# Bidirectional encoder layer: two feed-forward pieces per step beside the memory norm, the attention band as a TensorE bias, another opening order, and the second tile's attention inside the first tile

**Profile.** How to read it: one execution, slowest core, us unless ns; L and a number is a source line. 1 busy time by engine, 2 the same in 40 slices (tenths; PEclk the granted TensorE clock), 3 DMA queues, 4 the chain that set the end, 5 groups by cost and what they waited for, 6 DMA issues and landing times.

```text
span 2764.8 us, 39916 instructions; the slowest of 8 cores (2743.7 to 2764.8 us)
## 1 busy us (share of the span) xinstructions
PE 2367.8 (86%) x12217; PEld 1099.6 (40%) x12448; DVE 1573.7 (57%) x2458; ACT 1334.2 (48%) x2281; POOL 69.1 (2%) x188
## 2 busy tenths in 40 slices
PE   2789886778698989998999899989998999799996
PEld 1345442333343444343444343434343434343443
DVE  1878776535654665556455645574557455745351
ACT  2666664324635452645264526453645264536231
POOL 0000000000001000000000000000000000000000
PEclk9999997788899999999999999999999999999998
DMA  8556649585476755445544554455445544454453
GB/s 196 131 149 143 160 110 207 123 206 154 107 198 169 189 167 184 129 133 151 179 135 133 150 184 128 130 150 183 132 132 150 178 133 133 128 177 119 123 154 99
DMA packets 161947, 417.19 MB, mean 151 GB/s; under 512 B 25296, under 2 KB 48592, under 8 KB 159568
## 3 DMA queue, kind: packets, MB, share of 16 engines
q1 hardware_dynamic: 149936, 373.13, 45.3%
q0 software_dynamic: 11808, 41.49, 10.0%
HBM read 378.98 MB, written 77.07 MB: 165 GB/s over the span
## 4 chain that ended last, share of the span: by engine, by line
PE 64%; DVE 15%; issue 9%; ACT 6%; DMA 4%; SPq 0%; DVEq 0%; ACTq 0%; POOL 0%; POOLq 0%
PE ps L485 56%; DVE sb_BQ L1238 2%; ACT L841 2%; PE ps L692 2%; DVE sb_nT L1214 2%; DVE sb_W L1307 1%; DVE sb_h L1214 1%; PE ps L494 1%; DMA sb_mring<-wall 1%; DVE sb_MT L1223 1%; DMA obscr<-sb_MT 1%; DVE sb_MT L1226 1%; DVE sb_X L1389 1%; DMA sb_rsF<-pos 1%; DMA sb_mring<-wscr 1%
## 5 line engine op out<-in xcount | busy, mean ns | idle before, releaser
L485 PE MATMUL ps<-sb_nF,sb_fring 128*128 128x512 bf16 x2753 | 665.8, 392 | 12.8 <-DMA sb_fring<-wscr 4.7
L485 PE MATMUL ps<-sb_nT,sb_mring 128*128 128x512 bf16 x2263 | 539.3, 390 | 49.4 <-DVE sb_nT L1214 33.7
L485 PEld LDWEIGHTS ps<-sb_nF,sb_fring 128*128 128x128 bf16 x2816 | 279.4, 100 | 350.0 <-issue 45.4
L485 PEld LDWEIGHTS ps<-sb_nT,sb_mring 128*128 128x128 bf16 x2304 | 227.9, 100 | 334.2 <-issue 79.6
L485 PE MATMUL ps<-sb_act,sb_fring 128*128 128x512 bf16 x1373 | 326.9, 387 | 6.8 <-POOL sb_act L1710 4.4
L841 ACT ACT_TABLE_LOAD x164 | 210.4, 1283 | 37.0 <-PE ps L494 32.8
L1499 DVE TENSOR_TENSOR sb_act<-sb_cv,ps 128x510 bf16<-128x510 f32 x176 | 120.1, 683 | 180.3 <-ACT sb_cv L1130 138.5
L485 PEld LDWEIGHTS ps<-sb_act,sb_fring 128*128 128x128 bf16 x1408 | 138.3, 99 | 166.8 <-issue 18.8
L1019 ACT ACTIVATE sb_PT<-ps 128x512 bf16<-128x512 f32 (+1 forms) x192 | 100.9, 585 | 140.4 <-PE ps L679 138.3
L877 ACT CAST sb_S<-sb_W 128x512 bf16<-128x512 f32 x128 | 79.0, 617 | 167.7 <-DVE sb_W L1307 159.9
L1130 ACT ACTIVATE sb_cv<-sb_cv 128x510 f32<-128x510 f32 x176 | 111.9, 636 | 84.8 <-DVE sb_cv L1490 84.0
(11 more groups left out here) (186 smaller groups left out, 2983.6 us busy)
## 6 DMA issues: line engine op xcount, KB each, us to landing
sb_mring<-wscr SPq DMA_DIRECT2D x154, 512.0 KB, 4.0
sb_fring<-wscr SPq DMA_DIRECT2D x154, 512.0 KB, 3.8
sb_fring<-wscr SPq DMA_DIRECT2D x112, 352.0 KB, 3.1
sb_mring<-gvscr SPq DMA_DIRECT2D x64, 512.0 KB, 4.6
sb_h<-x SPq DMA_DIRECT2D x28, 1024.0 KB, 10.9
sb_fring<-wall POOLq DMA_DIRECT2D x38, 512.0 KB, 8.6
out<-sb_h SPq DMA_DIRECT2D x14, 1024.0 KB, 9.2
sb_mring<-wall POOLq DMA_DIRECT2D x22, 512.0 KB, 11.0
```

The source lines that it names most:

```text
L485: ins = pe.matmul(ps, wt[:, o:o + 128], rhs(k), start=start and k == 0, stop=stop and k == nk - 1)
```

**Starting point.**

| what | value |
|---|---|
| time, median of 3 runs | 2775.73 us (2767.14 to 3082.49) |
| profiled execution, its own time | 2765.79 us |
| span of the profile, slowest core | 2764.8 us (cores 2743.7 to 2764.8) |
| TensorE matmuls busy | 2367.8 us, 86% |
| VectorE busy | 1573.7 us, 57% |
| ScalarE busy | 1334.2 us, 48% |
| first matmul begins | 41.5 us |
| position load, on the chain of waits | from 8.1 to 32.3 us |
| TensorE clock granted, mean of this core | 0.935 |

**Reference program.**

```python
n = rms_norm(h, norm_mix)
q_r, fz_f, fz_b, i_r, g_r, q_a, k_a, v_a, gate_r, gate_a = split(n @ w_in)
# a) recurrence, 4 heads of 128, chunks of 64, forward and backward, summed
o = gla(silu(q_r), fz_f, i_r) + gla_reversed(silu(q_r), fz_b, i_r)
y_rec = (head_norm(o) * silu(g_r)) @ w_br_rec
# b) attention, 8 query heads and 2 key heads of 64, partial rotary
valid = (abs(qi - kj) <= 128) & (kj >= 0) & (kj < S)
s = where(valid, (q @ k.T) * 64 ** -0.5, -inf)
p = exp(s); p = p / (p.sum() + exp(sink))
y_att = (p @ v) @ w_br_att
h = h + (sigmoid(gate_r) * y_rec + sigmoid(gate_a) * y_att) @ w_mix_out
n = rms_norm(h, norm_mem)                    # memory attention, 256 tokens, 4 heads
h = h + softmax(n @ w_q @ k_mem.T / 16) @ v_mem @ w_o
n = rms_norm(h, norm_ffn)
u, g = split(n @ w_up)                       # 2 x 2816
h = h + (silu(conv3(g)) * u) @ w_down
out = rms_norm(h, final_norm)
```

**Patch.**

- `mix` is split into `amix` (projections, attention, recurrence: 38 pieces) and `bmix` (the other 64). `amix(1)` runs inside the last 37 pieces of `bmix(0)`, and `up(0)` wholly inside `bmix(1)`. To make room, tile 0 keeps its merged branches, its probabilities, gate values and memory-norm output in other buffers (`act_`, `cv`, `nF`), and the weight order of the ring follows the first use.
- In tiles 2 to 7, 14 of the 48 `up` pieces go two to a step into the seven steps from B0 + 32 on, where the memory norm stands, and 22 instead of 36 are spread over the steps from B0 + 18 on.
- The band is a bias of 0 or -30000, brought into the scores' PSUM bank by one matmul with the identity (128x128, 512 columns) ahead of the score matmuls, for each of 24 banks in a tile. VectorE's mask multiplication is gone.
- Opening: x of the last tile is loaded ahead of positions, memory and the other x; GpSimd starts its loads before its memsets; angles, sines and gate constants come behind the first norm.

```diff
-def weave(NT, norm, back, gates, scan, prep, mix, up, down):
+def weave(NT, norm, back, gates, scan, prep, amix, bmix, up, down):
 
     prepare = prep()
     for _ in norm(NT - 1):
@@ -249,22 +250,18 @@
         if t:
             others.append((norm(t - 1), spread(N_N, N_P, 2, N_P)))
         together(back(t), *others)
-    first = mix(0)
+    first = amix(0)
     together(scan(0), (first, spread(N_A1, N_S, 1, N_S)))
-    downs = {}
-    for t in range(NT):
-        if t == 0:
-            for _ in first:
-                pass
-            continue
-        others = []
-        if t > 1:
-            others.append((downs[t - 2], spread(N_D - EARLY_D, N_M, 8, 27)))
-        if t:
-            others.append((up(t - 1), [a + b for a, b in zip(spread(24, N_M, 6, B0), spread(24, N_M, B0 + 18, B0 + 52))] if t == 1 else [a + b for a, b in zip(spread(12, N_M, 27, B0), spread(N_U - 12, N_M, B0 + 18, B0 + 52))]))
-            downs[t - 1] = down(t - 1)
-            others.append((downs[t - 1], spread(EARLY_D, N_M, B0 + 56, N_M)))
-        together(mix(t), *others)
+    for _ in first:
+        pass
+    together(bmix(0), (amix(1), spread(B0, N_B, 27, N_B)))
+    downs = {0: down(0)}
+    together(bmix(1), (up(0), spread(N_U, N_B, 3, 54)), (downs[0], spread(EARLY_D, N_B, 58, N_B)))
+    for t in range(2, NT):
+        downs[t - 1] = down(t - 1)
+        together(itertools.chain(amix(t), bmix(t)), (downs[t - 2], spread(N_D - EARLY_D, N_M, 8, 27)),
+                 (up(t - 1), [a + b for a, b in zip([x + y for x, y in zip(spread(12, N_M, 27, B0), spread(14, N_M, B0 + 32, B0 + 39))], spread(N_U - 26, N_M, B0 + 18, B0 + 54))]),
+                 (downs[t - 1], spread(EARLY_D, N_M, B0 + 56, N_M)))
     for _ in downs[NT - 2]:
...
     MG = flat(BQ[:]).bitcast(BF16)[:, 0:8 * T].rearrange("p (k t) -> p k t", k=8)
+    MG0, PM0 = act_[:, 0:8, :], act_[:, 8:16, :]
     PM = flat(KK[:]).bitcast(BF16).rearrange("p (k t) -> p k t", k=8)
     GST = (flat(PT[:])[:, 0:SLOT], flat(cv[:]).bitcast(BF16)[:, 0:SLOT])
     TH = [LF[:, 0, :], LF[:, 1, :], LF[:, 2, :], LF[:, 3, :], MT[:, 0, :], MT[:, 1, :]]
+    TH0 = [flat(act_[:, 16 + 2 * i:18 + 2 * i, :]).bitcast(F32) for i in range(3)] + [cv[:, i, :] for i in range(3)]
+    mg = lambda t: MG if t else MG0
+    pm = lambda t: PM if t else PM0
+    th = lambda t: TH if t else TH0
+    nM = lambda t: nT if t else nF
+    rdm = lambda t, hd: MT[:, hd % 2, :] if t else cv[:, hd % 2, :]
...
+    def first_use(t, name):
+        if name in A_FIRST:
+            return place[("amix", (t,), A_FIRST[name])]
+        return place[("bmix", (t,), B_FIRST[name])]
+
+    m_plan = sorted(((t, n) for t in range(NT) for n in M_ITEMS), key=lambda item: first_use(*item))
...
+                pe_w.wait_ge(*of("bias"))
+                for s in range(2):
+                    pe.matmul(ps[s][:, :], cs("ident"), cs("band", p * T, (p + 1) * T), start=True, stop=False, skip_group_check=True)
                 for w, a, b, col in packs(t, NT, p):
                     for s in range(2):
                         ins = pe.matmul(ps[s][:, col:col + (b - a) * 128], KTw[64 * s:64 * s + 64, w * 128:(w + 1) * 128],
-                                        X[64 * s:64 * s + 64, OA + j, a * 128:b * 128], start=True, stop=True)
+                                        X[64 * s:64 * s + 64, OA + j, a * 128:b * 128], start=False, stop=True, skip_group_check=True)
...
-                    pe_w.wait_ge(*of("ptm", t, i, s))
+                    pe_w.wait_ge(*of("pt", t, i, s))
...
+        def constants():
+            table(SILU)
+            act_w.wait_ge(*of("gate", "smd"))
+            act.activation(sm[:, 16:24], sm[:, 32:40], AF.Tanh, scale=0.5).then_inc(*sig("lb"))
+            for i in range(2):
+                act_w.wait_ge(*of("ang", i))
+                act.activation(cv[:, i, 0:256], LF[:, i, 0:256], AF.Sin).then_inc(*sig("trig", i))
+            act.activation(cv[:, 2, 0:256], LF[:, 1, 0:256], AF.Sin, scale=-1.0).then_inc(*sig("trig", 2))
+            table(EXPLN)
+            act_w.wait_ge(*of("par"))
+            act.activation(sm[:, 24:32], pr("sink"), AF.Exp).then_inc(*sig("sink"))
+            act_w.wait_ge(*of("gate", "sm3"))
+            act_w.wait_ge(*of("sink"))
...
+            if t == NT - 1:
+                constants()
...
+            dve_w.wait_ge(*of("con"))
+            dve.tensor_scalar(cs("band"), cs("band"), -1.0, 30000.0, ALU.add, ALU.mult).then_inc(*sig("bias"))
...
-            def masked(i):
-                a = 128 if (i % 3 == 1 and t == 0) or (i % 3 == 2 and t == NT - 1) else 0
-                for s in range(2):
-                    p = PT[:, 2 * (i % 3) + s, a:T]
-                    dve_w.wait_ge(*of("pt", t, i, s))
-                    dve.tensor_tensor(p, p, cs("band", (i % 3) * T + a, (i % 3 + 1) * T), ALU.mult).then_inc(*sig("ptm", t, i, s))
...
                 if t:
                     dve_w.wait_ge(*of("dn", t - 1, 7, 1))
                 else:
-                    dve_w.wait_ge(*of("qr", 0, 3))
+                    dve_w.wait_ge(*of("vo", 0, 7))
...
+            elif n >= 2:
+                pool_w.wait_ge(*of("prep", "VO", 3, 1, 1))
             else:
-                pool_w.wait_ge(*of("prep", "VO", 3, 1, 1))
-                pool_w.wait_ge(*of("qr", 1, 3))
+                pool_w.wait_ge(*of("fz", 1, 0, 0))
                 pool_w.wait_ge(*of("ntst", 1))
             off, L = widx[m_plan[n][1]]
-            pool.dma_start(out=mring[:, n % NSLOT, 0:L], in_=wall_d[:, off:off + L]).then_inc(*dma(f"pring{n % NSLOT}", "m", n))
...
-                if n == 14 and t == 0:
+                if n == 1 and t == 0:
...
+        pool.dma_start(out=con[:], in_=con_d).then_inc(*dma("con"))
+        for i, (name, n) in enumerate(wall_names()[0]):
+            off = widx[name][0]
+            pool.dma_start(out=wb_home[name], in_=wall_d[:, off:off + n]).then_inc(*dma(f"wb{i}"))
         pool.memset(sm[:, 40:41], EPS).then_inc(*sig("eps"))
...
-            sp_w.wait_ge(*of("ms2", t - 1, 3, 1))
+            sp_w.wait_ge(*(of("ms2", t - 1, 3, 1) if t > 1 else of("gt", 0, 7, 1)))
...
+        sp.dma_start(out=par[:], in_=par_d).then_inc(*dma("par"))
         load_x(NT - 1)
-        sp.dma_start(out=par[:], in_=par_d).then_inc(*dma("par"))
+        sp_w.wait_ge(*of("con"))
         for f in range(8):
             sp.dma_start(out=ib[16 * f:16 * f + 16, :], in_=pos_d.rearrange("o (s c) -> (o s) c", c=256)).then_inc(*dma("pos"))
+        sp_w.wait_ge(*of("wb0"))
+        load_x(NT - 2)
         sp.dma_start(out=memT, in_=mem_d.rearrange("(k p) m -> p k m", p=128)).then_inc(*dma("memld"))
-        load_x(NT - 2)
         sp_w.wait_ge(*of("trig", 2))
```

More of the change, by code:

```diff
@@ L410, in emit @@
     P_ITEMS = [f"{n}{i}" for n in ("wk", "wv", "wqT", "wo") for i in range(4)]
-    m_plan = [(t, n) for t in range(NT) for n in M_ITEMS]
     f_plan = [("p", n) for n in P_ITEMS] + [(t, n) for t in range(NT) for n in F_ITEMS]
-    cast_m = lambda n: n < len(m_plan) and m_plan[n][0] == 0 and m_plan[n][1][0] not in "GV"
+    cast_m = lambda n: 0 <= n < len(m_plan) and m_plan[n][0] == 0 and m_plan[n][1][0] not in "GV"
+    cast_sem = lambda n: f"wb{n}" if n < 2 else f"pring{n % NSLOT}"
     cast_f = lambda n: n < len(f_plan) and f_plan[n][0] == 0
     pe_w, act_w, dve_w, pool_w, sp_w = (Waiter(e) for e in (nc.tensor, nc.scalar, nc.vector, nc.gpsimd, nc.sync))
+    A_FIRST = {f"{n}{i}": 4 * m + 2 * i for m, n in enumerate(("fz", "gr", "q")) for i in range(2)}
+    B_FIRST, a_ends, b_ends = {}, set(range(1, N_A1, 2)), set()
+    merged = {}
+    for n, (kind, j, side) in enumerate(MERGE):
+        name = f"g{j}" if kind == "g" else f"y{j // 2}"
+        B_FIRST.setdefault(name, n)
+        merged[name] = n
+    b_ends.update(merged.values())
+    for i in range(4):
+        for name, n in (("wout", 25), ("G", 39), ("VO", 51)):
+            B_FIRST[f"{name}{i}"] = n + 2 * i
+            b_ends.add(n + 2 * i + 1)
     place = {}
@@ L426, in counted @@
         return pieces
-    weave(NT, counted("norm", N_N), counted("back", N_P), counted("gates", N_G), counted("scan", N_S), counted("prep", N_PREP), counted("mix", N_M), counted("up", N_U), counted("down", N_D))
+    weave(NT, counted("norm", N_N), counted("back", N_P), counted("gates", N_G), counted("scan", N_S), counted("prep", N_PREP), counted("amix", B0), counted("bmix", N_B), counted("up", N_U), counted("down", N_D))
     here = [None]
@@ L477, in weights @@
             cast = cast_m(n) if kind == "m" else cast_f(n) or plan[n][0] == "p"
-            pe_w.wait_ge(*(of(f"pring{n % NSLOT}", kind, n) if cast else of(f"{kind}ring{n % NSLOT}", n)))
+            pe_w.wait_ge(*(of(cast_sem(n) if kind == "m" else f"pring{n % NSLOT}", kind, n) if cast else of(f"{kind}ring{n % NSLOT}", n)))
             at[kind] += 1
@@ L708, in mix, with bmix @@
                 yield
+        def bmix(t):
+            m_rhs = lambda k: nM(t)[:, k, :]
             item = {}
@@ L1051, in mix @@
```

(103 more changed lines are left out.)

49 lines of the change are left out of this document (29 added, 20 removed).

**Effect.** Faster: a run takes 1.6% less time than it did.

The changed kernel takes 2727.1 us (median of 4 runs, 2726.05 to 2729.91). Its ratio to the kernel before is 0.9842 (95% interval 0.9813 to 0.9871): 1.6% faster, about 44 us. In some executions of every version the cores of one die have a lower granted clock than the others and end later; the ratio leaves such executions out, and where an experiment met little else, its cores 0 to 3 are compared, over the executions in which these four were not slowed. For the changed kernel the median span of cores 0 to 3 was 2713.5 to 2719.2 us in its four runs (in the middle 2716.3). For the kernel before, measured again beside the experiments, it was 2751.1 to 2757.0 us in twelve runs.

The account below looks back on a forecast made before the run. TensorE was taken to bound the kernel, busy 2368 of 2765 us. Terms of 18 + 25 + 20 + 20 = 83 us less, from about 2771, gave 2688 us; predicted 2690 us, range 2645 to 2745.

Parts of the forecast that it names:

- First two tiles: From 400 to 600 us, the second tile's attention fills the first tile's norms and softmax, where TensorE idles 65 us: 25 us less.
- The fear that the cast loads would hold up the denser feed-forward: First tile's feed-forward casts, squeezed beside one half tile, delay TensorE; DMA share already 0.82 from 500 to 600 us.
- Memory norm: In tiles 2 to 7, fourteen feed-forward pieces (27 us) cover TensorE's 44.9 us wait at the norm: 20 us less.
- Band: VectorE loses 73.2 us of masking, TensorE gains 192 matmuls (46 us), 65 us of waits go: net 20 us less.
- 65 us of waits would go: TensorE's waits at L1389 (45.3 us), L1383 (31.5 us) and similar smaller ones come from VectorE being late; 65 us vanish.
- The rival in the forecast: L1389 waits are the recurrence's own chain and stay, bias matmuls paid nearly in full: near 2765 us; no separate chance given.
- Opening: First 40 us: position load, angles and sines move behind the first norm, so TensorE starts sooner: 15 to 20 us less.
- the 7.4 MB: Data already moving in the first 40 us at 185 GB/s, given as the reason for estimating only 15 to 20 us less.
- the 397 us: TensorE's idle time over the whole kernel before, the only time the change was said to be able to win from.

**Why the prediction was right on the main gain and wrong in three of its four terms.**

The forecast was 2690 us, 83 us less than about 2771, in four terms; measured were 2727 us and 44 us less. The time lies in the range, but faster by over 2% was given 0.75 and it was 1.6%. The main cause of the measured gain is the new order of the first two tiles: with that order alone undone the median span of cores 0 to 3 was 2744.2 to 2748.9 us, against 2713.5 to 2719.2 us for the changed kernel and 2751.1 to 2757.0 us for the kernel before. That the time fell into the range is in part luck, since three terms gave nothing or almost nothing and 9 us came that no term had.

- **First two tiles, forecast 25 us less: right, and under-sized.** The stretch from the first tile's recurrence to the second tile's memory attention fell from 393.8 to 362.6 us. Before, the first tile's gates, norms and memory attention ran alone, with TensorE busy 101 of 122 us; now the second tile's attention runs beside them, and the first tile's feed-forward beside dense work. The forecast counted idle time only. Undoing the order showed 22.8 us of idle time and 14.7 us of busy time: over the same stretch TensorE's granted clock was 0.94 in place of 0.90, so nearly the same matmuls took less. The Trainium skill, "TensorE: Matmul & The Clock Gate", part 1, says that "the default state is throttled, and activity releases the throttle"; this trace agrees, with 94% busy at 0.97 in the densest window against 84% busy at 0.91 in the second tile with the order undone. One detail missed: the wait at the first tile's memory norm, which the attention was to fill, stayed (8.5 us before, 9.0 after). The fear that the cast loads would hold up the denser feed-forward did not come true: at a DMA share of 0.85 no wait of TensorE beside it ended at a load.
- **Memory norm, forecast 20 us less: it gave nothing.** The mechanism was seen rightly, the wait at the memory norm fell from 19.4 to 0 us in tiles 2 to 7. But the 14 pieces were not new work: they were taken from the steps around the memory attention, and there the wait for the probabilities rose from 17.2 to 43.1 us. With the even spread put back both waits returned to 19.4 and 17.2 us, and the median span of cores 0 to 3 was 2714.8 us, the same time. The failed step is to have priced the place that was filled and not the place that was emptied.
- **Band, forecast 20 us less: it gave nothing.** The matmuls were priced nearly rightly: 46 us forecast, and with the mask back TensorE was busy 39 us less. The step that failed is that 65 us of waits would go. In tiles 2 to 7, 30.6 us went and 31.1 us of matmuls came, and with the mask back on VectorE the median span of cores 0 to 3 was 2715.0 to 2723.0 us, the same time within 3 us. The wait of the recurrence's matmuls for VectorE's normalised outputs (36.3 us before, 29.3 after) was blamed on the mask. With neither mask nor bias it is 39.0 us. The rival in the forecast, that this wait stays, had the right mechanism, but it let the matmuls be paid nearly in full. What does make VectorE late there is read from the order of its work (recurrence, feed-forward, normalisation) and not shown by a run. Leaving the bias out of the changed kernel, with no mask in its place, was worth about 17 us, and the mask costs the same within 3 us: much less than the 41.5 us of TensorE or the 73.2 us of VectorE that they occupy.
- **Opening, forecast 15 to 20 us less: nothing that is shown.** That the positions and sines stood ahead of the first norm was right. The step that failed is that x would be there without them: its first half was squared at 12 to 20 us, its second only at 32 to 40 us, and the first projection began at 46.8 us in place of 51.9. The forecast had even named the 7.4 MB that move in these 40 us, and still took 15 to 20 us off. Those 5 us were lost in the backward sweep, which ended at 401.5 us in place of 401.7; where is not shown. With the opening alone undone the median span of cores 0 to 3 was 3 us longer, within the scatter. With GpSimd's later weight loads held until x had landed, x was complete at 22 to 24 us and the first projection began at 39.9 us, so x was slowed by the loads beside it. The Trainium skill, "Trainium Kernel Development and Optimization", Key Constraints, says that DMAs issued from SyncE, ScalarE and GpSimd run on the same 16 engines and interleave; this run agrees, as holding GpSimd's loads brought SyncE's x sooner. The time of the slowest core did not change by it (2723.6 and 2729.5 us), but on cores 4 to 7 the sweep ended at 396.4 in place of 402.6 us.
- **Not forecast: 9 us in the first tile's recurrence.** It fell from 110.0 to 100.7 us. With the opening, the order of the two tiles or the spread of the feed-forward undone it stayed at 100.5 to 101.1 us, so none of these is the cause; with the mask back it was 103.1 us, so the mask is 2 us of it. For the other 7 us there is a reading of the two traces: in the kernel before, the store of the backward output, issued at 405.6 us, landed 18.2 us later and stood in the chain; the first two cast loads of the forward weights now start 13 pieces of the last backward tile earlier, and the store is no longer in the chain. Those loads were not moved back alone, so it is not shown by an experiment.

The store of before in its chain of waits, core 5:

```profile
405.60 18.22 DMA obscr<-sb_MT
423.90 0.59 ACT sb_MT L933
```

Where the forecast gain went: 20 us at the norm into the wait behind the probabilities, 20 us of the band into an even trade, and 18 us of the opening into the competition of loads and the sweep. Against that stand 6 us more in the first two tiles and 9 us in the first recurrence; 3 us were lost in the last stretch, which no run explains. That gives 83 - 20 - 20 - 18 + 6 + 9 - 3 = 37 us, which is what the two traces differ by in the mean of their cores (2755.4 and 2718.2 us). The other 7 us to the 44 measured lie between the traced execution of the kernel before and its others. The idle time that the forecast started from was too large as well: the 397 us belong to a core with missing matmul records, and on the six cores with complete ones it was 354 to 378 us.

**What to carry to other kernels.**

When filler work is moved into a gap, look up where it was taken from and what the gap there becomes. In this kernel's middle tiles, already filled, a move between two gaps was worth nothing, while new filler for a stretch that ran alone was worth more than its idle time, since the granted clock rose as well.

Before a wait is credited to an operation, ask whether it would end sooner without it. A run with the operation left out altogether prices it: here 17 us for something that occupied 41.5 us of one engine or 73.2 us of the other.

Before the busy times of two traces are compared, compare the number of their records. Here 231 missing matmuls made a rise of 18.7 us look like 41.6 us, which is just what the added matmuls would make.

**What was not expected of the hardware.**

The middle tiles take 276.6 us before and 276.7 us after, whether VectorE carries 24 multiplications of 0.42 us or TensorE 24 more matmuls of 0.216 us. Leaving both out saves only 2.1 us of a tile.

The granted clock was worth about 13 us in 400 us of the first two tiles, more than half of what the removed idle time itself gave (22.8 us). And a tile of 2 MB that needed 32 to 40 us to land beside GpSimd's weight loads was there at 22 to 24 us when only the constants and one weight loaded beside it.
